# A transformer block with split-float32 matmuls: four weight buffers placed at four different offsets modulo 256 bytes

## The chip, the cores and the metric

The kernel runs on one core of one Trainium2 chip. The metric is device time in microseconds (us) for one execution; lower is better. Three runs of the kernel before took 1696.01, 1698.51 and 1698.73 us, a median of 1698.51 us.

## What is computed

Two transformer blocks follow each other on 512 tokens of width 1024, all in float32. The parts that matter here are the large products of activations with weights; cut down, they are:

```python
def swiglu(x, w_in, w_out):                       # w_in 1024 x 5632, w_out 2816 x 1024
    gate, up = jnp.split(x @ w_in, 2, axis=-1)
    return (jax.nn.silu(gate) * up) @ w_out
x = x + 0.5 * rmsnorm(swiglu(rmsnorm(x), ...))    # first feed-forward
x = x + rmsnorm(mixer(rmsnorm(x), ...))           # convolution and mLSTM, x @ w_in (1024 x 3088), then @ w_out
x = x + 0.5 * rmsnorm(swiglu(rmsnorm(x), ...))    # second feed-forward
h = rms_norm(x) * (1 + scale) + shift             # second block
q, k, v, z_a, u, z_b, m_a, m_b = split(h @ w_in)  # 1024 x 8192
p_a = (attention(q, k, v) * silu(z_a)) @ w_branch_a
p_b = (pool(u) * silu(z_b)) @ w_branch_b
x = x + gate * ((sigmoid(m_a) * p_a + sigmoid(m_b) * p_b) @ w_out)
```

## The kernel before, in words

**Tiling.** Activations lie transposed in on-chip memory: channels on the 128 partitions, the 512 tokens along the row. All weights pass through one stream of "slots". A slot is 2048 float32 values on each partition (1 MB in all), that is 16 blocks of 128 x 128. Each slot makes the same way: a transfer issued by SyncE brings it into one of two buffers `raw`; ScalarE copies it, rounded to the format `float32r`, into one of two buffers `wh` (function `hi`, line 593; line 938 in the last branches); VectorE, or GpSimd in part of the attention, subtracts and writes the rest `raw - wh` into one of two buffers `wl` (lines 978, 1465 and 566); TensorE multiplies. Slot n uses buffer n % 2 of each kind, so even slots use `wh0` and `wl0`, odd slots `wh1` and `wl1`. The next transfer into a `raw` buffer waits for the subtraction that read it, and ScalarE's copy into `wh` waits for TensorE to have finished with the slot two places earlier (`slot_used`).

**The product.** An activation is kept as a high and a low part too. One block product is three matmuls (function `three`), each with a 128 x 128 stationary operand taken from `wh` or `wl` and a moving operand of 128 x 512:

```python
1516  nc.tensor.matmul(bank, w[0], m[0], start=start, stop=False)   # wh, high part
1517  nc.tensor.matmul(bank, w[0], m[1], start=False, stop=False)   # wh, low part
1518  return nc.tensor.matmul(bank, w[1], m[0], start=False, stop=stop)   # wl, high part
```

So a slot is 48 such matmuls, each with a weight load of its own. In the program's order the weights of the next matmul are loaded while one matmul streams. The order of the work on TensorE is written out by hand: `in_slot` (line 1520) goes over 8 blocks of input channels and 2 of output channels, `out_slot` (1537) and `last_slot` (1550) over 2 blocks of input channels and 8 of output channels. In the mixer and in the attention, small steps (scores, transposes, products with values) are put between the eight stages of a slot by tables (`MIXER`, `ATT_STEPS`); in the other parts the slots run without them.

**Which moving operand.** There are 127 slots. 94 of them stream `ah` and `al`: 44 on the input sides of the two feed-forward parts, 12 in the mixer, 16 in the attention (steps in between from the third on), 8 before the pooling (the first 2 still with attention steps), 8 in the final branches, 6 in output products (2 of the mixer's, 4 of the last). So 28 of the 94 have steps in between and 66 run without. The other 33 slots stream other tensors: 22 `rh`/`rl` (output sides of the feed-forward parts), 4 `gah`/`gal` and 4 `dh`/`dl` (final branches), 1 `dh`/`dl` (pooling), 2 `yh`/`yl` (mixer output).

**Where things lie.** The tensors are laid in the order in which they are declared, each rounded up to a multiple of 32 bytes per partition. The large ones at the front have sizes that are multiples of 256 bytes, so `xT`, `ah`, `al`, both `raw`, both `wh` and both `wl` all start at 128 bytes past a multiple of 256. Behind them lie small tensors of odd sizes, and with these `rh`, `rl`, `gah`, `gal`, `dh`, `dl`, `yh`, `yl` and `E` start at a multiple of 256, `q2` and `k2` 32 bytes past one, `k2m` and `q2m` 64 bytes past one. Blocks inside a tensor start at multiples of 512 bytes from its start. Below, the **distance** of a weight load is the start of the loaded block minus the start of the operand that streams meanwhile, modulo 256: it is 0 for `wh`/`wl` beside `ah`/`al`, and 128 for `wh`/`wl` beside `rh`, `gah`, `dh` or `yh`.

The declarations that the change touches are lines 139 to 145:

```python
139  xT = sb("xT", [P, KD, T])
140  ah = sb("ah", [P, KD, T], f32r)
141  al = sb("al", [P, KD, T], f32r)
142  raw = [sb(f"raw{i}", [P, SLOT]) for i in range(2)]
143  wh = [sb(f"wh{i}", [P, SLOT], f32r) for i in range(2)]
144  wl = [sb(f"wl{i}", [P, SLOT], f32r) for i in range(2)]
145  sq = sb("sq", [P, 2, T])
```

Of the kernel before, what the change touches and what calls it, by code (L numbers as in the profile page):

```python
# [16 lines left out]
fp32 = mybir.dt.float32  # L17
f32r = mybir.dt.float32r
# [5 lines left out]
P = 128  # L24
# [6 lines left out]
SLOT = 2048  # L31
# [96 lines left out]
def program(nc, a, out):  # L128
    with ExitStack() as ctx:
        keep = ctx  # L130

        def sb(name, shape, dt=fp32, where=None):
            return (where or keep).enter_context(nc.sbuf_tensor(name, shape, dt))
# [2 lines left out]
            return ctx.enter_context(nc.semaphore(name))  # L136


        xT = sb("xT", [P, KD, T])
        ah = sb("ah", [P, KD, T], f32r)  # L140
        al = sb("al", [P, KD, T], f32r)
        raw = [sb(f"raw{i}", [P, SLOT]) for i in range(2)]
        wh = [sb(f"wh{i}", [P, SLOT], f32r) for i in range(2)]
        wl = [sb(f"wl{i}", [P, SLOT], f32r) for i in range(2)]
        sq = sb("sq", [P, 2, T])
        rstd = sb("rstd", [P, T])
        r4 = sb("r4", [P, TB])
# [1764 lines left out]
```

## Time and profile before

| | us |
|---|---|
| median of three runs | 1698.51 |
| span of the profiled execution, first to last instruction | 1692.8 |
| what the median has beside that span | 5.7 |
| TensorE busy with matmuls, in the span | 1611.9 |
| TensorE weight loads (beside the matmuls) | 1290.0 |
| VectorE busy | 803.6 |
| ScalarE busy | 586.4 |
| GpSimd busy | 303.4 |

Only the span of the profiled execution is known, not a time of its own; the 5.7 us between it and the median are what lies around a span, as near as these numbers tell. TensorE's share is 95%, and a busy TensorE is not TensorE at its peak: what one matmul costs is read from the distance between the starts of two neighbours, not from the duration of one, since they are pipelined.

### The profile page before, as it was taken

How to read it: one execution, taken by the hardware profiler on the slowest of the kernel's cores; microseconds unless marked ns; L12 is line 12 of the kernel's file. 1: busy time of each engine (PE TensorE's matmuls, PEld its weight loads, DVE VectorE, ACT ScalarE, POOL GpSimd, SP SyncE). 2: the span in 40 equal slices, each digit the busy share in tenths (PEclk: the TensorE clock that was granted, in tenths of full speed). 3: DMA queues.
4: the chain of work that ended last, by engine and by line, in shares of the span. 5: the costliest groups of instructions: out<-in, count | busy, mean ns of one | idle time of the engine just before them, and what ended most of it. 6: DMA issues, size and time to landing. Idle time of an engine off the chain costs nothing.

```text
span 1692.8 us, 18847 instructions
## 1 busy us (share of the span) xinstructions
PE 1611.9 (95%) x7173; PEld 1290.0 (76%) x7173; DVE 803.6 (47%) x857; ACT 586.4 (35%) x759; POOL 303.4 (18%) x250
## 2 busy tenths in 40 slices
PE   7999999997999998999999997999998999999997
PEld 6888888886678886888888886666666678788876
DVE  4333334335666637333343237566666656422243
ACT  5222222233655334222222234445545433321222
POOL 4555556004000002000000001322332210000001
PEclk9999999998999998999999997999999999999999
DMA  5444444230121231333222230211112113333321
GB/s 182 156 143 138 141 148 137 99 98 27 50 75 50 75 117 57 100 99 99 94 86 93 99 99 25 73 53 50 50 50 73 51 50 100 100 100 99 99 75 50
DMA packets 135383, 150.68 MB, mean 89 GB/s; under 512 B 3104, under 2 KB 123036, under 8 KB 135340
## 3 DMA queue, kind: packets, MB, share of 16 engines
q1 hardware_dynamic: 131580, 137.40, 25.6%
q0 software_dynamic: 3616, 12.65, 2.4%
q8 instruction: 29, 0.48, 0.1%
q14 instruction: 14, 0.11, 0.0%
q10 hardware_dynamic: 144, 0.04, 0.0%
HBM read 147.98 MB, written 2.10 MB: 89 GB/s over the span
## 4 chain that ended last, share of the span: by engine, by line
PE 82%; DVE 8%; ACT 4%; issue 3%; POOL 2%; DMA 0%; SPq 0%; DVEq 0%; POOLq 0%; ACTq 0%
PE ps L1516 25%; PE ps L1518 25%; PE ps L1517 25%; DVE Gc L1320 3%; PE ps L1796 1%; POOL xT L517 1%; PE ps L1715 1%; ACT wh L593 1%; DVE acc L1019 1%; PE ps L1804 1%; PE ps L1577 1%; PE ps L1779 1%; PE ps L1805 1%; DVE wl L978 1%; POOL acc L511 1%
## 5 line engine op out<-in xcount | busy, mean ns | idle before, releaser
L1516 PE MATMUL ps<-ah,wh 128*128 128x512 f32 x1504 | 607.6, 404 | 15.3 <-DVE al L1011 9.4
L1518 PE MATMUL ps<-ah,wl 128*128 128x512 f32 x1504 | 592.3, 394 | 0.0
L1517 PE MATMUL ps<-al,wh 128*128 128x512 f32 x1504 | 591.8, 393 | 0.0
L978 DVE TENSOR_TENSOR wl<-raw,wh 128x2048 fp32r<-128x2048 f32 x93 | 213.0, 2291 | 403.2 <-ACT wh L593 402.8
L593 ACT ACTIVATE wh<-raw 128x2048 fp32r<-128x2048 f32 x110 | 210.6, 1914 | 492.7 <-PE ps L1518 492.7
L1516 PEld LDWEIGHTS ps<-ah,wh 128*128 128x128 f32 x1504 | 287.0, 191 | 82.1 <-issue 19.4
L1518 PEld LDWEIGHTS ps<-ah,wl 128*128 128x128 f32 x1504 | 285.9, 190 | 61.4
L1517 PEld LDWEIGHTS ps<-al,wh 128*128 128x128 f32 x1504 | 286.9, 191 | 54.3
L1518 PE MATMUL ps<-rh,wl 128*128 128x512 f32 x352 | 139.1, 395 | 0.0
L1516 PE MATMUL ps<-rh,wh 128*128 128x512 f32 x352 | 139.0, 395 | 0.0
L1517 PE MATMUL ps<-rl,wh 128*128 128x512 f32 x352 | 139.0, 395 | 0.0
L566 POOL TENSOR_TENSOR wl<-raw,wh 128x2048 fp32r<-128x2048 f32 x17 | 78.3, 4607 | 244.9 <-ACT wh L593 244.9
L1465 DVE TENSOR_TENSOR wl<-raw,wh 128x2048 fp32r<-128x2048 f32 x16 | 36.7, 2292 | 119.6 <-ACT wh L938 119.6
L1320 DVE TENSOR_TENSOR_SCAN Gc<-g,zero 128x128 f32<-128x128 f32 (+1 forms) x64 | 83.1, 1299 | 16.5 <-ACT be L820 16.5
L517 POOL TENSOR_TENSOR xT<-tt,xT 128x512 f32<-128x512 f32 x14 | 23.0, 1682 | 328.3 <-DVE tt L1038 328.3
L1518 PEld LDWEIGHTS ps<-rh,wl 128*128 128x128 f32 x352 | 66.1, 188 | 16.1
L1516 PEld LDWEIGHTS ps<-rh,wh 128*128 128x128 f32 x352 | 66.1, 188 | 16.0
L1517 PEld LDWEIGHTS ps<-rl,wh 128*128 128x128 f32 x352 | 66.1, 188 | 16.0
L1091 DVE TENSOR_TENSOR gt<-sg,ps 128x1024 f32<-128x1024 f32 x22 | 26.9, 1221 | 106.2 <-PE ps L1518 103.9
L938 ACT ACTIVATE wh<-raw 128x2048 fp32r<-128x2048 f32 x16 | 30.7, 1917 | 130.8 <-PE ps L1518 130.8
L526 POOL TENSOR_TENSOR ada_raw<-ada_raw,sc 128x1024 f32<-128x1024 f32 x24 | 60.8, 2531 | 83.7 <-DMA ada_raw<-in_w_ada 83.7
L551 POOL MEMSET vph<- 128x1024 f32 x1 | 1.0, 951 | 359.3 <-PE ps L1518 359.3
(282 smaller groups left out, 1698.6 us busy)
## 6 DMA issues: line engine op xcount, KB each, us to landing
raw<-in_w_ffn_in SPq DMA_DIRECT2D x43, 1024.0 KB, 5.1
raw<-in_w_ffn_out SPq DMA_DIRECT2D x22, 1024.0 KB, 4.9
raw<-in_w_in SPq DMA_DIRECT2D x36, 512.0 KB, 5.2
raw<-in_w_in SPq DMA_DIRECT2D x14, 1024.0 KB, 5.8
ada_raw<-in_w_ada POOLq DMA_DIRECT2D x24, 512.0 KB, 4.4
raw<-in_w_mix_in SPq DMA_DIRECT2D x10, 1024.0 KB, 5.2
raw<-in_w_mix_out SPq DMA_DIRECT2D x4, 1024.0 KB, 4.8
raw<-in_w_branch_a SPq DMA_DIRECT2D x4, 1024.0 KB, 5.0
```

The source lines that it names most:

```text
L517: nc.gpsimd.tensor_tensor(xT[:, k, :], tt[:, j % 2, :], xT[:, k, :], ALU.add).then_inc(x_ready, 1)
L526: chain.link(nc.gpsimd.tensor_tensor(ada_raw[:, :, :], ada_raw[:, :, :], sc[:, :].unsqueeze(2).to_broadcast([P, KD, P]), ALU.mult))
L566: nc.gpsimd.tensor_tensor(wl[n % 2][:], raw[n % 2][:], wh[n % 2][:].bitcast(fp32), ALU.subtract).then_inc(lo_done, 1)
L593: nc.scalar.activation(wh[n % 2][:], raw[n % 2][:], ACT.Copy).then_inc(hi_done, 1)
L938: nc.scalar.activation(wh[n % 2][:], raw[n % 2][:], ACT.Copy).then_inc(hi_done, 1)
L978: nc.vector.tensor_tensor(wl[n % 2][:], raw[n % 2][:], wh[n % 2][:].bitcast(fp32), ALU.subtract).then_inc(lo_done, 1)
L1091: nc.vector.tensor_tensor(gt[:], sg[:], ps[:, 2:4, :], ALU.mult).then_inc(ut_done, 1)
L1320: chain.link(nc.vector.tensor_tensor_scan(Gc[:, at:at + n][:, ::-1], g1[:, idx % 2, 0:n][:, ::-1], zero1[:].to_broadcast([P, n]), 1.0, ALU ...
L1465: nc.vector.tensor_tensor(wl[n % 2][:], raw[n % 2][:], wh[n % 2][:].bitcast(fp32), ALU.subtract).then_inc(lo_done, 1)
L1516: nc.tensor.matmul(bank, w[0], m[0], start=start, stop=False)
L1517: nc.tensor.matmul(bank, w[0], m[1], start=False, stop=False)
L1518: return nc.tensor.matmul(bank, w[1], m[0], start=False, stop=stop)
```

## The change

Each of the four weight buffers is declared with 64 unused bytes (16 float32 values per partition) behind it. `wh0` stays where it was, 128 bytes past a multiple of 256; `wh1` comes to 192, `wl0` to 0 and `wl1` to 64. All that is declared behind them moves by 4 x 64 = 256 bytes, so that its offset modulo 256 stays. No instruction is added, removed or moved.

The distances of the weight loads, as defined above, come to these values:

| moving operand | wh0 | wl0 | wh1 | wl1 |
|---|---|---|---|---|
| `ah`/`al`, before | 0 | 0 | 0 | 0 |
| `ah`/`al`, after | 0 | 128 | 64 | 192 |
| `rh`, `gah`, `dh`, `yh` and their low parts, before | 128 | 128 | 128 | 128 |
| the same, after | 128 | 0 | 192 | 64 |

```diff
+        def room(n):
+            keep.enter_context(nc.sbuf_tensor(f"room{n}", [P, 16], fp32))
+
         xT = sb("xT", [P, KD, T])
         ah = sb("ah", [P, KD, T], f32r)
         al = sb("al", [P, KD, T], f32r)
         raw = [sb(f"raw{i}", [P, SLOT]) for i in range(2)]
-        wh = [sb(f"wh{i}", [P, SLOT], f32r) for i in range(2)]
-        wl = [sb(f"wl{i}", [P, SLOT], f32r) for i in range(2)]
+        wh, wl = [], []
+        for n, (buffers, name) in enumerate(((wh, "wh0"), (wh, "wh1"), (wl, "wl0"), (wl, "wl1"))):
+            buffers.append(sb(name, [P, SLOT], f32r))
+            room(n)
         sq = sb("sq", [P, 2, T])
```

## Rows read from the trace of the kernel before

**Rows 1.** The page's head: the span, and the busy time of each engine.

```profile
span 1692.8 us, 18847 instructions
PE 1611.9 (95%) x7173; PEld 1290.0 (76%) x7173; DVE 803.6 (47%) x857; ACT 586.4 (35%) x759; POOL 303.4 (18%) x250
```

**Rows 2.** The chain that ended last: shares of the span by engine, by line.

```profile
PE 82%; DVE 8%; ACT 4%; issue 3%; POOL 2%; DMA 0%; SPq 0%; DVEq 0%; POOLq 0%; ACTq 0%
PE ps L1516 25%; PE ps L1518 25%; PE ps L1517 25%; DVE Gc L1320 3%; PE ps L1796 1%; POOL xT L517 1%; PE ps L1715 1%; ACT wh L593 1%; DVE acc L1019 1%; PE ps L1804 1%; PE ps L1577 1%; PE ps L1779 1%; PE ps L1805 1%; DVE wl L978 1%; POOL acc 
```

**Rows 3.** Groups of line 1516: names as out<-moving,stationary, count, busy us, mean ns, idle before.

```profile
L1516 PE MATMUL ps<-ah,wh 128*128 128x512 f32 x1504 | 607.6, 404 | 15.3 <-DVE al L1011 9.4 <-DVE al L1002 2.5 <-DVE wl L978 1.9
...
L1516 PE MATMUL ps<-rh,wh 128*128 128x512 f32 x352 | 139.0, 395 | 0.0
...
L1516 PE MATMUL ps<-dh,wh 128*128 128x512 f32 x80 | 31.7, 397 | 1.7 <-DVE p L1446 1.1 <-DVE sq L1446 0.6
...
L1516 PE MATMUL ps<-gah,wh 128*128 128x512 f32 x64 | 25.3, 395 | 0.0
...
L1516 PE MATMUL ps<-yh,wh 128*128 128x512 f32 x32 | 12.6, 395 | 0.0
```

**Rows 4.** The slot's preparation: VectorE's and ScalarE's groups, and the transfer (us to landing).

```profile
L978 DVE TENSOR_TENSOR wl<-raw,wh 128x2048 fp32r<-128x2048 f32 x93 | 213.0, 2291 | 403.2 <-ACT wh L593 402.8
L593 ACT ACTIVATE wh<-raw 128x2048 fp32r<-128x2048 f32 x110 | 210.6, 1914 | 492.7 <-PE ps L1518 492.7
...
raw<-in_w_ffn_in SPq DMA_DIRECT2D x43, 1024.0 KB, 5.1
```

**Rows 5.** TensorE in order of time (start us, us, what), first feed-forward: 48 matmuls apart.

```profile
239.69 0.39 PE L1516 MATMUL ps<-ah,wh 128*128 128x512 f32 x1
...
250.57 0.39 PE L1516 MATMUL ps<-ah,wh 128*128 128x512 f32 x1
```

**Rows 6.** The same view, a slot of the final branches on `gah`: 48 matmuls apart.

```profile
1466.04 0.40 PE L1516 MATMUL ps<-gah,wh 128*128 128x512 f32 x1
...
1477.24 0.39 PE L1516 MATMUL ps<-ah,wh 128*128 128x512 f32 x1
```

**Rows 7.** The same view at the lower clock, in the attention: four matmuls apart.

```profile
1197.29 0.63 PE L1517 MATMUL ps<-al,wh 128*128 128x512 f32 x1
...
1199.00 0.63 PE L1518 MATMUL ps<-ah,wl 128*128 128x512 f32 x1
```

**Rows 8.** That stretch by windows: us, busy (x), granted clock, DMA share, GB/s.

```profile
1197.20:1199.30 2.10, 2.10 (x6) 0.50 0.00 0
```

**Rows 9.** Groups at 460.6 to 460.75 us (mixer): `E` is loaded beside the L1518.

```profile
L1518 PE MATMUL ps<-ah,wl 128*128 128x512 f32 x1 | 0.4, 396 | 0.0
L1516 PE MATMUL ps<-ah,wh 128*128 128x512 f32 x1 | 0.4, 389 | 0.0
```

**Rows 10.** Groups at 1063.45 to 1063.55 us (attention): `q2` is loaded beside it.

```profile
L1518 PE MATMUL ps<-ah,wl 128*128 128x512 f32 x1 | 0.4, 397 | 0.0
```

**Rows 11.** Order of time at 473 us (mixer): `k2m` is loaded beside the first.

```profile
473.29 0.39 PE L1518 MATMUL ps<-ah,wl 128*128 128x512 f32 x1
473.51 0.40 PE L1693 MATMUL ps<-q2m,k2m 128*128 128x512 f32 x1
```

**Rows 12.** Groups at 655.2 to 655.3 us (second feed-forward): the matmul started at 655.26.

```profile
L1518 PE MATMUL ps<-ah,wl 128*128 128x512 f32 x1 | 0.4, 388 | 0.0
```

**Rows 13.** The weight load behind that matmul, in order of time.

```profile
655.56 0.19 PEld L1516 LDWEIGHTS ps<-ah,wh 128*128 128x128 f32 x1 [0.34 <-DVE al L1011]
```

**Rows 14.** TensorE in order of time between two steps of the attention, twice: five apart.

```profile
1064.50 0.39 PE L1517 MATMUL ps<-al,wh 128*128 128x512 f32 x1
...
1065.64 0.60 PE L1785 MATMUL ps<-ident,v 128*128 128x128 f32 x4
...
1102.41 0.40 PE L1517 MATMUL ps<-al,wh 128*128 128x512 f32 x1
...
1103.57 0.22 PE L1778 MATMUL ps<-k,q 128*128 128x128 f32 x1
```

## The prediction

> **What bounds the kernel now.** I read the page's head first: matmuls are in flight for 95% of the span, twice VectorE's share [rows 1]. The chain of waits agrees: TensorE holds 82% of it, and the three lines of the block product 25% each [rows 2]. So the time is first of all the number of these matmuls times the distance between two starts. The groups give the number: line 1516 has 1504 with `ah`, 352 with `rh`, 80 with `dh`, 64 with `gah` and 32 with `yh` [rows 3]; lines 1517 and 1518 have as many, so 4512 matmuls stream `ah`/`al` and (352 + 80 + 64 + 32) x 3 = 1584 stream something else. The idle times in the slot's preparation say who waits: ScalarE's copies stood idle 492.7 us behind TensorE's line 1518, VectorE's subtraction 402.8 us behind that copy [rows 4].
>
> The distance is then read from the instructions in order of time. In the first feed-forward, 48 matmuls take 250.57 - 239.69 = 10.88 us, 226.7 ns each [rows 5]. In the final branches a slot that streams `gah` takes 1477.24 - 1466.04 = 11.20 us, 233.3 ns each [rows 6]. The slots beside it stream `ah` with the same lines and buffers; what differs is where the moving operand lies, 128 bytes from the weights modulo 256 (and in another part of the memory). At the lower granted clock, 0.50, four matmuls on `ah` take 1.71 us, 427.5 ns each [rows 7, 8], and 512 columns at 1.2 GHz are 426.7 ns: nothing is lost there. At 2.4 GHz 512 columns would be 213.3 ns, so 13.4 ns are lost beside `ah` and 20.0 ns beside `gah`. Where the operands lie matters at the full clock, then; the question is whether it is the weights' place.
>
> **What a weight load does to the matmul that streams beside it.** In a quiet stretch an `ah` matmul lasts 389 ns. With `E` (distance 128) loaded beside it, the same line lasts 396 ns [rows 9]; with `q2` (distance 160), 397 ns [rows 10]. With `k2m` (distance 192) the next start comes after 0.22 us, no later than usual [rows 11]. And when the next load came only at 655.56 us, 0.30 us after the start, so that nothing was loaded beside it, the matmul lasted 388 ns [rows 12, 13]. I read from this that a load at distance 0 costs about 1 ns, one at 192 about nothing, and ones at 128 and 160 cost 7 to 8 ns. The durations' ends are modelled, so I trust their sign more than their size.
>
> A disturbance lasts. Behind a step in the attention, five `ah` intervals with loads at distance 0 take 1.14 us in one place and 1.16 us in another [rows 14], 230.0 ns on average, though in a quiet stretch they would take 226.7. It looks as if load and stream must fall into step, and as if 226.7 ns were what is reached when they have.
>
> **The change part by part.** It moves three of the four buffers by 64, 128 and 192 bytes, and all behind them by 256. It issues no instruction and no wait, and no queue changes its order.
>
> *Plain `ah` slots.* 66 of the 94, or 66 x 48 = 3168 matmuls. Even slots load `wh0`, `wh0`, `wl0` at distances 0, 0, 128: one load in three disturbs, before five quiet intervals have passed. I take the 230.0 ns of [rows 14]. Odd slots load at 64, 64, 192. No row shows 64, so I bound it by the quiet 226.7 below and by 233.3, where every load is at distance 128, above; I take 231.7, midway between 230.0 and 233.3, as nearest to a slot without any load at 0. Their mean is 230.8: + 4.1 ns x 3168 = + 13.0 us. The bounds are + 3.7 us (only `wl0` costs: 7 / 3 = 2.3 ns in each of the 1584 of even slots) and + 6.6 x 3168 = + 20.9 us.
>
> *`ah` slots with steps between.* 28 x 48 = 1344 matmuls, already near 230.0 ns, and partly waiting for the attention's other engines: I take nothing. Bounds: 1344 x 3.3 ns = 4.4 us either way.
>
> *Slots on other operands.* 1584 matmuls at 233.3. Even slots now load at 128, 128, 0, odd ones at 192, 192, 64. These are mixtures too, so I give them the same mean of 230.8: - 2.5 x 1584 = - 4.0 us. Bounds: 0, and - 6.6 x 1584 = - 10.5 us if they came to the quiet 226.7.
>
> *Copy, subtraction and transfer.* ScalarE and VectorE write to and read from the moved buffers: 1914 and 2291 ns a slot; with a transfer of 5.1 us that is 9.3 us [rows 4], against 10.9 us in which TensorE works off a slot. I take no cost. A fifth more on both would be 0.8 us a slot, still under TensorE's time. Were that cover gone, 0.8 us on each of 127 slots would be some 100 us; I see nothing that takes it away, since a slower TensorE gives more cover.
>
> **Sum.** + 13.0 - 4.0 = + 9.0 us, nearly all of it on the chain that sets the end. The span was 1692.8 us; with the 5.7 us by which the median of the runs is longer, the base is 1698.5 us, and the forecast 1698.5 + 9.0 = 1707.5 us. Behind TensorE nobody becomes late: ScalarE and VectorE wait a little longer.
>
> **A gain beyond these bounds** would need the 13.4 ns to go that are lost even in the quiet state. Against it: without any load beside it the matmul of [rows 12] was only 1 ns shorter than with one. The Trainium skill, "TensorE: Matmul & The Clock Gate", section "Wait — 56ns, not 53.3ns?", has columns / 2.4 GHz + 2.5 ns for the distance of warm matmuls; by it, 215.8 ns would be within reach, an estimate of 10.9 ns less on each `ah` matmul. The 226.7 ns of this trace disagree with it.
>
> **Rivals.**
> *Faster: the loads at 128 are the fault, and the spread cures them.* The other operands lose their 128 on two loads in three and settle at 226.7, and `ah` keeps its step with loads at 64 and 192, as with `k2m`: 1698.5 - 10.5 = 1688.0 us; with the stretches between steps calmed too, - 4.4 more, 1683.6. For it: `k2m` at 192 cost nothing. Against it: `wl0` comes to 128 beside `ah`, where `E` cost 7 ns, and there are two plain `ah` matmuls for each of the others. It decides where the plain `ah` matmuls lose less than 10.5 us / 3168 = 3.3 ns each, against the 4.1 of the forecast.
> *No change: only the moving operand's place matters.* Its offset is the same after as before, and `gah` would keep 233.3, `ah` 226.7: 1698.5 us. For it: all slow streams lie in another part of the memory than `ah`; then [rows 9, 10] would be the steps' doing. That the change does nothing belongs here. The Trainium skill says in "TensorE: Matmul & The Clock Gate", section "Step-by-step: what each phase is for", that loading the next weights takes no read bandwidth from the running matmul; by that rule this rival holds, while [rows 9, 10] speak against it.
> *Much slower: no slot falls into step.* Every plain `ah` matmul loses the 8 ns that [rows 10] show, and the stretches between steps lose the 3.3 ns of their bound: 8 x 3168 + 3.3 x 1344 = + 29.8 us, 1728.3 us. Against it: streams with all loads at 128 average 233.3, 6.6 ns more than the quiet `ah`, not 8.
>
> **How the numbers follow.** Forecast 0.42, much slower 0.08, no change 0.20, faster 0.30. A difference under 0.2%, 3.4 us, cannot be told from none here; the forecast's value and the far rival lie above that, so slower is 0.50, same 0.20, faster 0.30. Alone, the forecast reaches from 1698.2 us (+ 3.7 - 4.0) to 1719.4 (+ 20.9 and no gain elsewhere). The range takes in the faster case down to 1683 and goes up to 1722, and leaves out the far rival and a little below.
>
> **What would show it.** In the changed kernel, 48 starts in the first feed-forward: 10.88 us again means no change, 11.0 to 11.2 the forecast, and even and odd slots should differ. A `gah` slot should fall below 11.20 us. In the groups, line 1518 or 1516 on `ah` should last longer than 389 ns in quiet stretches. The forecast is wrong if `ah` slots keep 10.88 us or fall below it, or if VectorE's subtraction instead of TensorE comes to end the waits.

## The result, and the profile after the change

The changed kernel took 1713.15 to 1719.13 us in four runs, a median of 1715.94 us; the kernel before, with one more run, 1698.62. The ratio is 1.0107 with a 95% interval of 1.0091 to 1.0122: slower by 17.3 us between the medians, 18.2 by the ratio, where 9.0 were forecast. The sign, the place and the range held; the loss came out about twice the forecast.

The page's head and the chain of waits of the kernel after, to be held against [rows 1, 2] (all line numbers are 5 higher than before):

```profile
span 1715.9 us, 18847 instructions
...
PE 1636.3 (95%) x7173; PEld 1298.6 (76%) x7173; DVE 805.7 (47%) x857; ACT 587.4 (34%) x759; POOL 308.1 (18%) x250
...
PE 83%; DVE 7%; ACT 3%; issue 3%; POOL 2%; DMA 0%; SPq 0%; DVEq 0%; POOLq 0%; ACTq 0%
```

The number of instructions is the same, and TensorE is what became busier: + 24.4 us, while the span grew by 23.1. VectorE, ScalarE and GpSimd gained 2.1, 1.0 and 4.7 us. The two profiled executions lie further apart than the medians do, 23.1 against 17.3 us; working by stages goes against the first, the ratio against the second. Executions of one kernel differ with the clock granted to TensorE, which was 0.971 of full speed on average in the one before and 0.967 in the one after: of the seventeen runs of the kernel before beside the first four experiments, the two at 0.972 took 1691.58 and 1692.48 us, the three at 0.966 1703.14 to 1704.04. Every run whose own span is on record lasts 1.6 to 1.8 us longer than it, so of the 5.7 us that were put around the span, about 4 are the distance of the profiled execution from the median.

The groups of the kernel after, to be held against [rows 3, 4]:

```profile
L1521 PE MATMUL ps<-ah,wh 128*128 128x512 f32 x1504 | 613.3, 408 | 14.5 <-DVE al L1016 9.3 <-DVE al L1007 2.5 <-DVE wl L983 1.4
...
L1521 PE MATMUL ps<-rh,wh 128*128 128x512 f32 x352 | 139.2, 395 | 0.0
...
L1521 PE MATMUL ps<-gah,wh 128*128 128x512 f32 x64 | 25.2, 394 | 0.0
```

```profile
L983 DVE TENSOR_TENSOR wl<-raw,wh 128x2048 fp32r<-128x2048 f32 x93 | 213.1, 2291 | 410.1 <-ACT wh L598 409.8
L598 ACT ACTIVATE wh<-raw 128x2048 fp32r<-128x2048 f32 x110 | 211.1, 1919 | 502.9 <-PE ps L1523 502.8
```

The mean on `ah` rose from 404 to 408 ns, the mean on `rh` and `gah` stayed within 1 ns. The subtraction takes 2291 ns as before and the copy 1919 against 1914: moving the buffers costs these engines nothing, and they wait longer for TensorE (502.9 against 492.7 us).

How much one matmul costs is read from the starts again. The instructions of the kernel after in order of time: two neighbouring slots of the first feed-forward, the even one first, and the slot on `gah`; each start is 48 matmuls behind the one above it in its pair.

```profile
243.53 0.39 PE L1521 MATMUL ps<-ah,wh 128*128 128x512 f32 x1
...
254.64 0.39 PE L1521 MATMUL ps<-ah,wh 128*128 128x512 f32 x1
...
265.76 0.40 PE L1521 MATMUL ps<-rh,wh 128*128 128x512 f32 x1
...
1486.89 0.40 PE L1521 MATMUL ps<-gah,wh 128*128 128x512 f32 x1
...
1498.08 0.39 PE L1521 MATMUL ps<-ah,wh 128*128 128x512 f32 x1
```

Even slot: 11.11 us, 231.5 ns a matmul. Odd slot: 11.12 us, 231.7 ns. Before, both kinds took 10.88 us, 226.7 ns [rows 5]; there the same two slots start at 238.33 and 249.21 us, and the next at 260.09. The slot on `gah`: 11.19 us against 11.20 [rows 6].

So far these are the slots without steps. For the mixer and the attention's 16 slots with steps, windows from the first matmul of the stage to the first one behind it: the length, TensorE's busy time, the granted clock as a share of 2.4 GHz, the transfers' share and GB/s. In the kernel before and then in the kernel after:

```profile
404.94:593.31 188.37, 186.57 (x888) 0.99 0.20 62
1064.18:1376.04 311.86, 283.63 (x1280) 0.93 0.21 57
```

```profile
411.08:603.84 192.76, 192.57 (x888) 0.96 0.20 62
1080.67:1395.46 314.79, 285.02 (x1280) 0.93 0.21 57
```

The mixer went from 188.37 to 192.76 us, the attention's slots with steps from 311.86 to 314.79: + 4.4 and + 2.9 us. The plain `ah` slots account for 4.9 ns x 3168 = 15.5 us (231.6 against 226.7), and what remains of the 23.1 is 0.3 us.

The attention ran at the same granted clock in both, 0.93, the mixer did not: 0.99 and 0.96. What that is worth is read from three of the runs below, the mixer again: the weights moved by 256 bytes, the streams moved, and distances 32 and 160.

```profile
406.66:596.57 189.91, 188.12 (x889) 0.98 0.20 62
402.84:589.34 186.50, 184.73 (x889) 1.00 0.20 63
411.42:599.99 188.57, 187.34 (x888) 1.00 0.21 63
```

In the first two and in the kernel before, the mixer's `ah` matmuls have one pace, 228.0 to 228.2 ns on average over the intervals under 245 ns, and the mixer takes 186.50, 188.37 and 189.91 us at 1.00, 0.99 and 0.98. In the third the pace is 233.2 ns at clock 1.00: 5.1 ns more cost 2.1 us. By that proportion, an estimate, the 3.3 ns by which the changed kernel's pace in the mixer is higher (231.5) cost 1.4 us; the other 3.0 of the + 4.4 stand beside the lower clock of that execution. The run that moves `wl0` alone agrees, with 192.06 us at 0.96 and 230.0 ns. These are single executions.

### The profile page after: what moved, and what is told of

It reads as the page before. It is cut to its first block, busy times and chain, and to the rows that moved or that the text cites. A ratio compares the mean times of both kernels' runs of the same rounds, so it can differ in the third digit from the quotient of the medians.

```text
span 1715.9 us, 18847 instructions
## 1 busy us (share of the span) xinstructions
PE 1636.3 (95%) x7173; PEld 1298.6 (76%) x7173; DVE 805.7 (47%) x857; ACT 587.4 (34%) x759; POOL 308.1 (18%) x250
## 4 chain that ended last, share of the span: by engine, by line
PE 83%; DVE 7%; ACT 3%; issue 3%; POOL 2%; DMA 0%; SPq 0%; DVEq 0%; POOLq 0%; ACTq 0%
PE ps L1521 26%; PE ps L1523 25%; PE ps L1522 25%; DVE Gc L1325 3%; PE ps L1801 1%; POOL xT L522 1%; PE ps L1720 1%; ACT wh L598 1%; DVE acc L1024 1%; PE ps L1809 1%; PE ps L1582 1%; PE ps L1784 1%; PE ps L1810 1%; POOL acc L516 1%; DMA raw<-in_w_ffn_in 0%
## 5 line engine op out<-in xcount | busy, mean ns | idle before, releaser
L1521 PE MATMUL ps<-ah,wh 128*128 128x512 f32 x1504 | 613.3, 408 | 14.5 <-DVE al L1016 9.3
L1523 PE MATMUL ps<-ah,wl 128*128 128x512 f32 x1504 | 602.4, 401 | 0.0
L1522 PE MATMUL ps<-al,wh 128*128 128x512 f32 x1504 | 599.3, 399 | 0.0
L983 DVE TENSOR_TENSOR wl<-raw,wh 128x2048 fp32r<-128x2048 f32 x93 | 213.1, 2291 | 410.1 <-ACT wh L598 409.8
L598 ACT ACTIVATE wh<-raw 128x2048 fp32r<-128x2048 f32 x110 | 211.1, 1919 | 502.9 <-PE ps L1523 502.8
L1521 PEld LDWEIGHTS ps<-ah,wh 128*128 128x128 f32 x1504 | 290.3, 193 | 85.0 <-issue 19.1
L1521 PE MATMUL ps<-rh,wh 128*128 128x512 f32 x352 | 139.2, 395 | 0.0
L531 POOL TENSOR_TENSOR ada_raw<-ada_raw,sc 128x1024 f32<-128x1024 f32 x24 | 66.3, 2763 | 82.8 <-DMA ada_raw<-in_w_ada 82.8
L1521 PEld LDWEIGHTS ps<-rh,wh 128*128 128x128 f32 x352 | 66.0, 188 | 16.2
```

The lines of the kernel that those rows point to most:

```text
L531: chain.link(nc.gpsimd.tensor_tensor(ada_raw[:, :, :], ada_raw[:, :, :], sc[:, :].unsqueeze(2).to_broadcast([P, KD, P]), ALU.mult))
L598: nc.scalar.activation(wh[n % 2][:], raw[n % 2][:], ACT.Copy).then_inc(hi_done, 1)
L983: nc.vector.tensor_tensor(wl[n % 2][:], raw[n % 2][:], wh[n % 2][:].bitcast(fp32), ALU.subtract).then_inc(lo_done, 1)
```

## The experiments

Three theories stood at the start. **Distance** (theory 1 in the expectations): a stream reaches 226.7 ns only if the loads beside it are at distance 0 modulo 256. **Equality** (theory 2): the four buffers must have one offset among themselves, wherever the stream lies. **Place** (theory 3): the part of the memory in which the moving operand lies sets its pace, whatever the weights do.

### The streams moved, the weights left

```diff
         h7 = sb("h7", [P, T])
+        rest = sb("rest", [P, 32])
```

> The four weight buffers stay where they were; 128 unused bytes behind h7 move rh, gah, dh, yh and all else that is declared later to 128 past a multiple of 256, so that every block matmul streams at distance 0 from its weights. Theory 1 (distance: a stream reaches 226.7 ns only where all loads beside it are at distance 0 modulo 256): 48 matmuls on gah take 10.88 us instead of 11.20, and 1584 x 6.6 ns = 10.5 us go, about 1688 us. Theory 2 (equality: what counts is that the four weight buffers have one offset among themselves): gah keeps 11.20 us, no change. Theory 3 (the part of the memory in which the moving operand lies makes gah slow): gah keeps 11.20 us, no change.

Measured: 1686.67 us, ratio 0.9932 (0.9908 to 0.9957), 11.2 us less than the kernel before beside it (1697.86). Its instructions in order of time:

```profile
249.85 0.39 PE L1517 MATMUL ps<-ah,wh 128*128 128x512 f32 x1
...
260.73 0.39 PE L1517 MATMUL ps<-rh,wh 128*128 128x512 f32 x1
...
1457.19 0.39 PE L1517 MATMUL ps<-gah,wh 128*128 128x512 f32 x1
...
1468.07 0.39 PE L1517 MATMUL ps<-ah,wh 128*128 128x512 f32 x1
```

The slot on `ah` takes 10.88 us as ever, and the slot on `gah` now takes 10.88 too. `gah` lies in the same part of the memory as before, 128 bytes further: place and equality are out for it, and the 10.5 us that the distance theory asked for came. Its median is the lowest of the study.

### All four weight buffers moved together

In the next three, `n` is 128, 64 and 256 bytes; unused bytes behind bring all that follows to its old offset modulo 256.

```diff
+        ahead = sb("ahead", [P, n // 4])
         wh = [sb(f"wh{i}", [P, SLOT], f32r) for i in range(2)]
         wl = [sb(f"wl{i}", [P, SLOT], f32r) for i in range(2)]
+        behind = sb("behind", [P, (256 - n) // 4])
```

(With 256 the last line is left out.)

> All four weight buffers move by 128 bytes together; distance 128 beside ah, 0 beside rh, gah, dh, yh. Theory 1: the two kinds change places, 48 matmuls on ah take 11.20 us and on gah 10.88; + 6.6 x 3168 = + 20.9 us on the plain ah slots, up to + 4.4 in those with steps, - 10.5 on the others: 1709 to 1714 us. Theory 2: the buffers are still equal, so ah keeps 10.88 and gah 11.20, no change. Theory 3: no change.

Measured: 1706.83 us, ratio 1.0052 (1.0033 to 1.0072), + 9.0 us. In order of time, a slot on `ah` and the one on `gah`:

```profile
243.35 0.39 PE L1518 MATMUL ps<-ah,wh 128*128 128x512 f32 x1
...
254.51 0.39 PE L1518 MATMUL ps<-ah,wh 128*128 128x512 f32 x1
...
1479.33 0.39 PE L1518 MATMUL ps<-gah,wh 128*128 128x512 f32 x1
...
1490.22 0.40 PE L1518 MATMUL ps<-ah,wh 128*128 128x512 f32 x1
```

The kinds changed places: 11.16 us (232.5 ns) on `ah`, 10.89 (226.9 ns) on `gah`. No moving operand among them has another offset than before, only the weights have. A slot on `ah` is a little better than the 11.20 expected, 0.04 us on each; the interval, 1703.5 to 1710.1 us, takes in the lower end of what was expected, 1709.

> All four weight buffers move by 64 bytes together; distance 64 beside ah, 192 beside the others. Theory 1: ah leaves its quiet step, 48 matmuls take 11.1 to 11.2 us as in the changed kernel; the others stay near 11.2; + 15 to + 25 us. Theory 2: no change, ah at 10.88 us. Theory 3: no change.

Measured in one run: 1714.81 us. A slot on `ah` and one on `rh`:

```profile
244.56 0.39 PE L1518 MATMUL ps<-ah,wh 128*128 128x512 f32 x1
...
255.76 0.39 PE L1518 MATMUL ps<-ah,wh 128*128 128x512 f32 x1
...
277.95 0.39 PE L1518 MATMUL ps<-rh,wh 128*128 128x512 f32 x1
...
288.94 0.39 PE L1518 MATMUL ps<-rh,wh 128*128 128x512 f32 x1
```

`ah` at distance 64: 11.20 us, 233.3 ns. `rh` at distance 192: 10.99 us, 229.0 ns. With four equal buffers `ah` lost its pace: equality is out. Distances are not alike either, 192 is better than 64 or 128. The Trainium skill says, in "TensorE: Matmul & The Clock Gate", section "Step-by-step: what each phase is for", that loading the next weights takes nothing from the running matmul's reads; here only the loads' place changed, and the matmuls beside them went from 226.7 to 233.3 ns. So in this kernel a load does cost the running matmul something; where the two meet, no run shows.

> All four weight buffers move by 256 bytes, and all behind them too. If the distance counts modulo 256 (theory 1 as stated): no change, ah at 10.88 us for 48 and gah at 11.20. If it counts modulo 512 or more: ah leaves its quiet step, 11.1 us or more, + 15 us or more. Theories 2 and 3: no change.

Measured in one run: 1697.57 us, beside 1697.86. A slot on `ah` starts at 239.09 and the next at 249.97 us, 10.88; one on `rh` at 272.04 and the next at 283.24, 11.20. 256 bytes act as no distance.

### The two parts of the change alone

Both use one loop that declares the buffers in the order `wh0`, `wl0`, `wh1`, `wl1` with gaps ahead of them, in float32 values; unused bytes behind make up to a multiple of 256.

```diff
-        wh = [sb(f"wh{i}", [P, SLOT], f32r) for i in range(2)]
-        wl = [sb(f"wl{i}", [P, SLOT], f32r) for i in range(2)]
+        wh, wl = [None, None], [None, None]
+        for n, (buffers, i, gap) in enumerate(((wh, 0, 0), (wl, 0, 32), (wh, 1, 32), (wl, 1, 0))):
+            if gap:
+                sb(f"room{n}", [P, gap])
+            buffers[i] = sb(f"{'wh' if buffers is wh else 'wl'}{i}", [P, SLOT], f32r)
```

(This is the first of the two.)

> Of the change only the move of wl0: even slots load wh0, wh0, wl0 at distances 0, 0, 128 beside ah, odd slots all at 0 as before. If one load out of three at another distance throws the slot out of step, and each slot is for itself: even ah slots at 231.5 ns as in the changed kernel, odd ones at 226.7; about half of the change's cost, + 8 us, 1706 us. If wl0 alone costs only its own third (distance 128 costs 6.6 ns when all loads have it): even slots at 228.9, + 3.5 us.

Measured: 1702.71 us beside 1695.45, ratio 1.0040 (1.0024 to 1.0057). An even slot and the odd one behind it:

```profile
241.17 0.39 PE L1519 MATMUL ps<-ah,wh 128*128 128x512 f32 x1
...
252.26 0.39 PE L1519 MATMUL ps<-ah,wh 128*128 128x512 f32 x1
...
263.14 0.40 PE L1519 MATMUL ps<-rh,wh 128*128 128x512 f32 x1
```

Even 11.09 us (231.0 ns), odd 10.88 (226.7). One load in three at distance 128 costs 4.4 ns a matmul on average, 13 ns per load; all three at 128 cost 5.8 each in the run with all weights moved by 128 and 6.6 on `gah` before. So a load doesn't just pay for its own distance. Which matmuls pay is read from the groups of that even slot (the mean ns stand behind the busy time):

```profile
L1521 PE MATMUL ps<-ah,wl 128*128 128x512 f32 x17 | 6.7, 397 | 0.0
L1520 PE MATMUL ps<-al,wh 128*128 128x512 f32 x16 | 6.3, 396 | 0.0
L1519 PE MATMUL ps<-ah,wh 128*128 128x512 f32 x16 | 6.2, 389 | 0.0
```

The load of `wl0`, the one at 128, starts together with the matmul of L1520 (both at 245.56 us in one case). That matmul lasts 396 ns, the one behind it (L1521) 397, though the load beside it is at distance 0 again, and the third 389, as all three do at distance 0. The starts agree: averaged over ten even slots, the steps from L1519, L1520 and L1521 to the next start are 226.7, 232.5 and 234.2 ns. So one strange load slows two matmuls, its neighbour by 5.8 ns and the next by 7.5. Whether the next one pays for the delay ahead of it or for using the weights from the strange place, no run separates.

```diff
-        for n, (buffers, i, gap) in enumerate(((wh, 0, 0), (wl, 0, 32), (wh, 1, 32), (wl, 1, 0))):
+        for n, (buffers, i, gap) in enumerate(((wh, 0, 0), (wl, 0, 0), (wh, 1, 16), (wl, 1, 32))):
...
+        behind = sb("behind", [P, 16])
```

> The other part alone: odd slots load wh1, wh1, wl1 at distances 64, 64, 192 beside ah, even slots all at 0. Each slot for itself: odd ah slots at 231.6 ns as in the changed kernel, even ones at 226.7, + 9 us, 1707 us; the two parts add up to the change's cost. Each load for its own: odd slots (2 x 233.3 + 228.9) / 3 = 231.8, hardly to be told apart from that here.

Measured: 1708.36 us beside 1695.45, ratio 1.0074 (1.0053 to 1.0096).

```profile
241.00 0.40 PE L1520 MATMUL ps<-ah,wh 128*128 128x512 f32 x1
...
251.90 0.40 PE L1520 MATMUL ps<-ah,wh 128*128 128x512 f32 x1
...
263.02 0.39 PE L1520 MATMUL ps<-rh,wh 128*128 128x512 f32 x1
```

Even 10.90 us (227.1 ns); odd 11.12 (231.7), as odd slots in the changed kernel. The parts add up: 0.40% + 0.74% = 1.14%, against 1.07% for the change.

### One load in three at 192

```diff
-        for n, (buffers, i, gap) in enumerate(((wh, 0, 0), (wl, 0, 32), (wh, 1, 32), (wl, 1, 0))):
+        for n, (buffers, i, gap) in enumerate(((wh, 0, 0), (wl, 0, 48), (wh, 1, 0), (wl, 1, 16))):
```

The same loop: even slots load at 0, 0, 192 beside `ah`, odd ones at 192, 192, 0.

> Even slots load wh0 at distance 0 and wl0 at 192 beside ah, odd slots wh1 at 192 and wl1 at 0. All loads at 192 gave 228.9 ns and all at 0 gave 226.7. If each load pays for its own distance: even slots 226.7 + 2.2 / 3 = 227.4, odd slots 226.7 + 2 x 2.2 / 3 = 228.2. If one load at another distance than its neighbours throws the whole stream out of step: 230 or more in both, more than with all loads at 192.

Measured in one run: 1701.98 us. An even slot and an odd one on `ah`, and then the first two on `rh`, even and odd:

```profile
242.15 0.39 PE L1519 MATMUL ps<-ah,wh 128*128 128x512 f32 x1
...
253.24 0.39 PE L1519 MATMUL ps<-ah,wh 128*128 128x512 f32 x1
...
264.23 0.40 PE L1519 MATMUL ps<-rh,wh 128*128 128x512 f32 x1
...
275.29 0.39 PE L1519 MATMUL ps<-rh,wh 128*128 128x512 f32 x1
...
286.38 0.40 PE L1519 MATMUL ps<-rh,wh 128*128 128x512 f32 x1
```

Even slot: 11.09 us, 231.0 ns, worse than the 229.0 of all three at 192; odd slot: 10.99 us, 229.0. One load at 192 costs the even slot more than three do; in the odd case the one load at 0 neither helps nor hurts. Neither expectation fits both, but the sum of single prices is out: 227.4 was its number for the even slots. On `rh` the same buffers lie at 128, 128, 64 in even slots and at 64, 64, 128 in odd ones: 11.06 us (230.4 ns) and 11.09 (231.0), less than the 232.5 to 233.3 of all at 128 and the 233.3 of all at 64. A mixture can thus be slower or faster than both of its parts.

### Other distances

The same loop, for 32 and 160 and then for 96 and 224:

```diff
+        for n, (buffers, i, gap) in enumerate(((wh, 0, 8), (wl, 0, 0), (wh, 1, 32), (wl, 1, 0))):
...
+        for n, (buffers, i, gap) in enumerate(((wh, 0, 24), (wl, 0, 0), (wh, 1, 32), (wl, 1, 0))):
```

> Even slots' buffers (wh0, wl0) stand 32 bytes further, odd slots' (wh1, wl1) 160 bytes further; beside ah the distances are 32 and 160, beside the others 160 and 32. If the memory is cut into pieces of 64 bytes: distance 32 acts as 0 (226.7 ns on ah) and 160 as 128 (232.4). If the cost runs smoothly between the points already known (64: 233.3, 128: 232.4 to 233.3, 192: 228.9, 0: 226.7): 32 gives about 230, 160 about 231. In both, the others at the same distance give the same pace as ah.

> Even slots' buffers stand 96 bytes further, odd slots' 224. Pieces of 64 bytes: 96 acts as 64 (233.3 ns), 224 as 192 (228.9). Smooth: 96 about 233, 224 about 228.

Measured in one run each: 1716.48 and 1726.45 us. In order of time, the slots on `ah` start at 243.89, 255.09 and 266.29 us in the first, 11.20 us (233.3 ns) at both 32 and 160; in the second at 244.16, 255.39 and 266.59: 11.23 us (234.0) at 96 and 11.20 (233.3) at 224. Slots on `rh`, where even and odd exchange these distances, agree: 11.20 us at 160 and at 32, 11.24 at 96 and 11.20 at 224. So of eight distances in steps of 32, only 0 gives 226.7 ns; 192 gives 229, and all others 232 to 234. Neither a division into 64 bytes nor a smooth curve fits.

For finer distances the buffers keep their places, 64 values wider, and the blocks are cut out of them at an offset.

```diff
-        wh = [sb(f"wh{i}", [P, SLOT], f32r) for i in range(2)]
-        wl = [sb(f"wl{i}", [P, SLOT], f32r) for i in range(2)]
+        wh_wide = [sb(f"wh{i}", [P, SLOT + 64], f32r) for i in range(2)]
+        wl_wide = [sb(f"wl{i}", [P, SLOT + 64], f32r) for i in range(2)]
+        wh = [wh_wide[i][:, (4, 60)[i]:(4, 60)[i] + SLOT] for i in range(2)]
+        wl = [wl_wide[i][:, (4, 60)[i]:(4, 60)[i] + SLOT] for i in range(2)]
```

> The weight buffers keep their places, but even slots' blocks start 16 bytes behind them and odd slots' 240 bytes; distances 16 and 240 beside ah, 144 and 112 beside the others. If only the exact distance 0 is in step: both at about 233 ns, + 21 to + 25 us. If a piece of 32 bytes counts as one: 16 acts as 0 (226.7), 240 as 224 (233.3).

Measured in one run: 1703.28 us. The first three starts below are of the first feed-forward, the next three of the second, each an even slot and the odd one behind it; the last four are two slots on `gah` in the final branches, each with the start behind it:

```profile
238.84 0.39 PE L1518 MATMUL ps<-ah,wh 128*128 128x512 f32 x1
...
249.72 0.39 PE L1518 MATMUL ps<-ah,wh 128*128 128x512 f32 x1
...
260.60 0.39 PE L1518 MATMUL ps<-rh,wh 128*128 128x512 f32 x1
...
779.26 0.40 PE L1518 MATMUL ps<-ah,wh 128*128 128x512 f32 x1
...
790.45 0.39 PE L1518 MATMUL ps<-ah,wh 128*128 128x512 f32 x1
...
801.42 0.40 PE L1518 MATMUL ps<-ah,wh 128*128 128x512 f32 x1
...
1475.96 0.39 PE L1518 MATMUL ps<-gah,wh 128*128 128x512 f32 x1
...
1487.16 0.39 PE L1518 MATMUL ps<-ah,wh 128*128 128x512 f32 x1
...
1519.98 0.40 PE L1518 MATMUL ps<-gah,wh 128*128 128x512 f32 x1
...
1530.87 0.39 PE L1518 MATMUL ps<-ah,wh 128*128 128x512 f32 x1
```

In the first, both distances run at 226.7 ns (10.88 us a slot); in the second, the same code at the same distances runs at 233.1 (11.19 us) and 228.5 (10.97 us). `gah` at distance 144 takes 11.20 us (233.3 ns) once and 10.89 (226.9) 44 us later. The granted clock is 1.00 in all of these stretches. So at 16, 240 and 144 the distance alone does not set the pace, and both expectations fall: one steady pace for a distance is not always there. What else in the stretch sets it was not found.

```diff
-        wh = [wh_wide[i][:, (4, 60)[i]:(4, 60)[i] + SLOT] for i in range(2)]
-        wl = [wl_wide[i][:, (4, 60)[i]:(4, 60)[i] + SLOT] for i in range(2)]
+        wh = [wh_wide[i][:, (52, 44)[i]:(52, 44)[i] + SLOT] for i in range(2)]
+        wl = [wl_wide[i][:, (52, 44)[i]:(52, 44)[i] + SLOT] for i in range(2)]
```

> Distances 208 and 176 beside ah, 80 and 48 beside the others. 192 gave 228.9 ns, 160 and 224 gave 233.3. If pieces of 32 bytes count as one: 208 acts as 192 (228.9), 176 as 160 (233.3). If single distances count: both at about 233.

Measured in one run: 1708.27 us. On `ah` the slots start at 242.11, 253.24 and 264.29 us: 231.9 ns at 208 and 230.2 at 176. Neither number was expected, and the two come in the opposite order to what pieces of 32 bytes would give.

### The steps' operands too

```diff
         r4 = sb("r4", [P, TB])
+        sb("pad1", [P, 56], where=keep)
...
         scrap = sb("scrap", [P, 4])
+        sb("pad2", [P, 56], where=keep)
...
         h7 = sb("h7", [P, T])
+        sb("pad3", [P, 48], where=keep)
...
```

In the same way 56 unused values stand behind each of `vS`, `ux` and `Gc`.

> As others_at_128, and with more unused bytes the operands of the mixer's and the attention's small steps (E, vS, q2, k2, Wt, vp, k2m, hs, acc, tt, ident) come to 128 past a multiple of 256 too. If it is the distance of the steps' loads that throws ah out of its quiet step there: the intervals in the attention's slots fall from 230 towards 227 ns, up to 3.3 x 1344 = 4.4 us less than others_at_128, 1682 to 1687 us. If it is the change of width and format between step and slot: intervals stay near 230 and the time is that of others_at_128, 1686 us.

Measured: 1688.80 us beside 1698.11, ratio 0.9950 (0.9936 to 0.9965). No gain over the first experiment's 0.9932; the two intervals overlap. Averaged over the intervals under 245 ns between block matmuls of the attention's 16 slots with steps, the pace was 230.7 ns (512 intervals), against 230.1 in both the kernel before and the first experiment. What disturbs the stream behind a step is not the distance of the step's operands; that it is the change of width and format, the other expectation, was not tested by itself.

## Why the prediction was right or wrong

**What bounds the kernel**: right. TensorE stayed at 95% of the span, and nearly all the loss lies in the starts of its matmuls.

**The mechanism**: right in its main part, and now shown from both sides. Moving the weights alone and moving the streams alone changed the pace as the distance asked, 256 bytes did nothing in the one run with them, and of the rivals "no change" (place) fell. What it had wrong is how the distances of the three loads in a slot add up, as the terms below show. "Faster" fell because the other operands gained nothing and `ah` lost its pace. "Much slower" fell too: the plain `ah` slots lost 4.9 ns, not 8.

**The size** was off in three terms, and each erred the same way.

*Slots on other operands*, forecast - 4.0 us: the step that failed is "these are mixtures too, so I give them the same mean". They stayed at 11.19 against 11.20 us a slot, so nothing came. A mixture of distances need not lie between its parts. One load in three at 0, beside two at 128, brought `gah` nothing, and the run with one load in three at 192 shows it plainly, 231.0 ns against 229.0 with three.

*`ah` slots with steps between*, forecast nothing, bounds 4.4 us either way: + 4.4 in the mixer and + 2.9 in the attention, 7.3 together. "Already near 230.0 ns" was read from two places in the attention [rows 14] and carried over to the mixer, where it was not so: averaged over the mixer's 497 intervals under 245 ns the pace was 228.2 before and, over 484, 231.5 after. By the proportion worked out above that is about 1.4 of the mixer's 4.4 us, an estimate; the other 3.0 stand beside a granted clock of 0.96 against 0.99. In the attention, at one clock, 230.1 became 231.6 (512 intervals each), 1.1 us on 768; the other 1.8 us there were not taken apart.

*Plain `ah` slots*, forecast + 13.0: the odd slots' 231.7 was met (231.7), by luck in part, since it was the middle of two other numbers and no row stood for distance 64. The even slots were put at 230.0, the pace of five intervals behind a step, and came to 231.5; the run with `wl0` alone shows what that number left out: each strange load slows two matmuls and not one. That is 1.5 x 1584 = 2.4 us. With it, + 15.5.

Together 15.5 + 7.3 = 22.8 us on the profiled execution, against 23.1 of its span. Without the 3.0 us that stand beside the mixer's lower clock it is 19.8, within the 15.5 to 20.7 us of the ratio's interval; the medians lie 17.3 apart.

**Copy, subtraction and transfer**: right, 2291 and 1919 ns a slot, still hidden. **A gain beyond the bounds**: in no trace of the fourteen kernels did 48 block matmuls in a row take less than 10.88 us, so the 13.4 ns lost even then are open. What the memory does at distance 0 that it doesn't do elsewhere was not shown: only its effect was.

**Reading single loads** from the durations misled in part. `k2m` at distance 192 seemed free [rows 11], but with all loads at 192 the pace was 229.0; `q2` at 160 seemed to cost 8 ns [rows 10], and with all loads at 160 it was 6.6. `E` at 128 seemed to cost 7 ns [rows 9], and the 7 / 3 ns of the forecast's lower bound took that for the whole price; behind such a load the next matmul pays as much again. One load shows that the distance matters, not what a stream of them costs.

## What to carry to other kernels

Where float32r matmuls of 512 columns run back to back at the full granted clock, as here, place the stationary and the moving operand at the same offset modulo 256 bytes: here 128 unused bytes ahead of the other streams bring 0.7%, and spreading the weight buffers costs 1.1%. Before spreading or padding a buffer, look for two streams in the trace that differ by address alone and compare their starts over a whole slot, not their durations.

## What the runs showed of the hardware that was not expected

The pace of a matmul depends on where the weights of the next one lie, seen from the operand that streams: with all loads of a slot at one distance 226.7 ns at 0, 229.0 at 192, 232.5 to 234.0 at 32, 64, 96, 128, 160 and 224 bytes. One load at 128 or 192 among two at 0 costs 4.4 to 4.8 ns a matmul on average; where only `wl0` lay at 128, it slowed the matmul beside it by 5.8 ns and the one behind by 7.5, and the third not at all. The distance is not everything: at 16 bytes the same loop ran at 226.7 ns in one stage and at 233.1 in another, and at 144 bytes `gah` ran at 233.3 and 226.9 ns in one and the same stage.
